# A hybrid decoder step: queries and softmax scores moved within the scan's filler work, transposes a turn later, constants loaded first

**Profile.** The page is one execution under the profiler, slowest core; times in us unless marked ns, Lnnn a source line. Parts: engine busy times, 40 slices in busy tenths (PEclk is TensorE's granted clock), DMA queues, the critical chain, the costliest instruction groups (busy, mean ns, idle before and its releaser), DMA issues.

```text
span 2360.1 us, 36838 instructions; the slowest of 8 cores (2346.3 to 2360.1 us)
## 1 busy us (share of the span) xinstructions
PE 1935.2 (82%) x12066; PEld 933.8 (40%) x12066; DVE 974.2 (41%) x2139; ACT 905.9 (38%) x2029; POOL 398.0 (17%) x514
## 2 busy tenths in 40 slices
PE   3698857868789974787999986688999986689897
PEld 2354423323334442343444443343344443344453
DVE  3233646312214265643326266553335245552312
ACT  2343554202306454522326444431345545441211
POOL 0001323100000132301211133221120043120000
PEclk9899979988999996998999997899999998799999
DMA  7768645899994442355666353257565322125332
GB/s 169 175 155 184 152 115 123 213 216 227 212 234 150 134 117 63 101 188 195 233 217 207 112 136 90 55 148 265 190 241 181 121 94 89 37 85 171 122 139 86
DMA packets 65049, 362.32 MB, mean 154 GB/s; under 512 B 7344, under 2 KB 8880, under 8 KB 37712
## 3 DMA queue, kind: packets, MB, share of 16 engines
q1 hardware_dynamic: 44960, 252.40, 31.0%
q0 software_dynamic: 19904, 107.55, 23.4%
HBM read 351.44 MB, written 82.93 MB: 184 GB/s over the span
## 4 chain that ended last, share of the span: by engine, by line
PE 61%; DMA 13%; ACT 9%; issue 8%; DVE 8%; POOL 1%; DVEq 0%; SPq 0%; ACTq 0%; POOLq 0%
PE ps L630 28%; PE ps L908 5%; DMA WR<-wpk 5%; PE ps L719 4%; PE ps L858 4%; PE ps L875 3%; PE ps L701 3%; DMA wsc<-WR 3%; ACT Ltt L1194 3%; DMA MCt<-nrm_bc 2%; DVE yb L1377 2%; ACT ynbt L1069 1%; PE ps L635 1%; DMA cons<-consts 1%; PE ps L885 1%
## 5 line engine op out<-in xcount | busy, mean ns | idle before, releaser
L630 PE MATMUL ps<-G,WR 128*128 128x512 bf16 (+1 forms) x4032 | 949.2, 386 | 43.0 <-DMA WR<-wpk 25.9
L630 PEld LDWEIGHTS ps<-G,WR 128*128 128x128 bf16 x4032 | 384.6, 99 | 484.9 <-issue 99.0
L1377 DVE TENSOR_TENSOR MCt<-Ltt,MCt 128x512 bf16<-128x512 bf16 x128 | 111.9, 875 | 198.3 <-ACT Ltt L1194 198.2
L1194 ACT ACTIVATE Ltt<-ps,nbi 128x128 bf16<-128x128 f32 x512 | 146.5, 373 | 115.7 <-PE ps L747 114.0
L908 PE MATMUL ps<-WR,HB 128*128 128x512 bf16 x704 | 158.8, 386 | 14.0 <-DMA WR<-wpk 12.1
L1377 DVE TENSOR_TENSOR HB<-sA,ps 128x512 bf16<-128x512 f32 x88 | 60.5, 687 | 264.0 <-PE ps L630 211.8
L1383 DVE SCALAR_TENSOR_TENSOR sA<-sA,ps 128x512 f32<-128x512 f32 x96 | 65.9, 687 | 218.9 <-PE ps L875 139.4
L1298 ACT ACTIVATE sA<-ps 128x512 f32<-128x512 f32 x88 | 52.6, 597 | 200.8 <-PE ps L630 200.7
L858 PE MATMUL ps<-G,WR 128*128 128x512 bf16 x512 | 128.3, 396 | 0.9 <-DVE X L1383 0.9
L781 PE MATMUL ps<-cstb,ynbt 128*128 128x128 bf16 x256 | 26.3, 229 | 110.7 <-ACT ynbt L1069 110.7
L875 PE MATMUL ps<-YN,WR 128*128 128x512 bf16 x512 | 116.9, 382 | 0.0
(11 more groups left out here) (249 smaller groups left out, 2720.6 us busy)
## 6 DMA issues: line engine op xcount, KB each, us to landing
WR<-wsc SPq DMA_DIRECT2D x105, 1024.0 KB, 5.5
WR<-wpk POOLq DMA_DIRECT2D x39, 1024.0 KB, 11.8
WR<-wsc SPq DMA_DIRECT2D x48, 768.0 KB, 4.9
wsc<-WR SPq DMA_DIRECT2D x35, 1024.0 KB, 11.0
WR<-wpk POOLq DMA_DIRECT2D x16, 768.0 KB, 10.2
wsc<-WR SPq DMA_DIRECT2D x16, 768.0 KB, 8.1
G<-st_ssmT POOLq DMA_DIRECT2D x11, 1024.0 KB, 7.9
sssmT<-G POOLq DMA_DIRECT2D x11, 1024.0 KB, 6.7
```

Of the source, the lines that this page charges most:

```text
L630: ins = pe.eng.matmul(bank[:, 0:cn], w3[:, k, c0:c0 + 128], G1[:, k, 0:cn], start=k == 0, stop=k == 7)
L1194: ins = act.eng.activation(out=Lt[n % 3][:, hh, :], in_=BANK[step][:, hh * 128:(hh + 1) * 128], func=AF.Exp, bias=nbi[:, h0 + hh:h0 + hh + 1])
L1377: return dve.eng.tensor_tensor(out=out, in0=in0, in1=in1, op=op)
```

**Old kernel.**

| | before |
|---|---|
| time, median of 3 runs (lowest to highest) | 2505.46 us (2368.98 to 2618.74) |
| profiled execution, its time | 2361.66 us |
| its span, slowest core (all cores) | 2360.1 us (2346.3 to 2360.1) |
| granted clock, mean of each core | 0.926 to 0.932 |
| TensorE busy | 1935.2 us, 82% |
| VectorE busy | 974.2 us, 41% |
| ScalarE busy | 905.9 us, 38% |
| GpSimd busy | 398.0 us, 17% |
| DMA | 362.32 MB, 154 GB/s |
| a projection's matmul (line 630), mean | 386 ns, eight to a projection |

**Reference program.**

```python
def mixer_block(xn, mem_k, mem_v, ...):
    sc_b, sc_c, sc_x, z, xbc, dt_raw, q, gates = split(xn @ w_in)
    conv_u, sc_new = causal_depthwise_conv(sc_c * sc_x, sc_hist, sc_conv_w)   # branch A, width 3
    y_a = (sc_b * conv_u) @ w_sc_out
    xbc_c = silu(causal_depthwise_conv(xbc, ssm_hist, ssm_conv_w) + ssm_conv_b)  # branch B, width 4
    xs, bm, cm = split(xbc_c)
    y_ssd, ssm_new = ssd_chunked(xs, dt, a, bm, cm, s0)                       # 32 heads x 64, state 128, chunk 128
    y_ssd = (y_ssd + ssm_d * xs) * silu(z)
    y_b = group_rmsnorm(y_ssd, ssm_norm_w, 4) @ w_ssm_out
    scores = einsum(q, mem_k) * 256 ** -0.5                                   # branch C, 4 heads, 256 memory tokens
    y_c = einsum(softmax(scores), mem_v) @ w_attn_o
    g_a, g_b, g_c = split(sigmoid(gates))
    return (g_a * y_a + g_b * y_b + g_c * y_c) @ w_merge_o

x = x + mixer_block(rmsnorm(x), ...)
x = x + swiglu(rmsnorm(x))           # then a final rmsnorm
```

**Modification.**

- The filler of the scan begins with two blocks of branch A, then the eight queries; each of the eight scores and its transposes are placed among the other six blocks of branch A. The weights' order follows.
- ScalarE's scaling of a pair (now step ynb) stays at lag 6, the transposes S4 go to lag 7 and S5 to lag 8; the scan has 39 turns.
- The constants are the first load. The diagonals for branch A are built after the memory values. Memory keys and values leave through eight staging areas (four in ostg, four in G3) instead of two.
- In the merge, the first norm turn comes after the third row block instead of the second; the others are spread with the first units of the samples' states, which start two steps earlier; the states take their slots by another rule.

```diff
@@ -64,6 +64,9 @@
 DSPLIT = ((0, 8), (8, 7), (15, 7))
 PLAN, WTOT = slab_plan()
 TILE_SLABS = [k for k in PLAN if k[0] not in ("mk", "mv", "dt")]
+
+_q = TILE_SLABS.index(("q", 0))
+TILE_SLABS[_q:_q + 4] = [("A", 0), ("A", 1), ("q", 0), ("q", 1)]
 MEM_SLABS = [k for k in PLAN if k[0] in ("mk", "mv")]
...
@@ -75,27 +78,35 @@
 
 
 
-    NP, NU = 16, 38
-    fill = []
-    for c in range(8):
-        fill += [(("A1", c), 8), (("A2", c), 8), (("A4", c), 8)]
+    NP, NU = 16, 39
+
+    def branch_a(c):
+        o = [(("A1", c), 8), (("A2", c), 8), (("A4", c), 8)]
         if t == 0:
-            fill.append((("s_A", c), 4))
+            o.append((("s_A", c), 4))
         if c:
-            fill.append((("A3", c - 1), 3))
-    fill.append((("A3", 7), 3))
-    if t == 0:
-        fill.append((("s_va",), 0))
+            o.append((("A3", c - 1), 3))
+        return o
+
+    fill = branch_a(0) + branch_a(1)
     for b in range(8):
         fill.append((("q", b), 8))
         if t == 0 and b % 4 == 3:
             fill.append((("s_q", b // 4), 6))
     its = [(j, hp) for j in range(4) for hp in range(2)]
-    for n, it in enumerate(its):
-        fill.append((("sc",) + it, 4))
-        if n:
-            fill.append((("pT",) + its[n - 1], 2))
-    fill.append((("pT",) + its[-1], 2))
+    sc = [(("sc",) + it, 4) for it in its]
+    pT = [(("pT",) + it, 2) for it in its]
+    n = 0
+    for s in [s for c in range(2, 8) for s in branch_a(c)] + [(("A3", 7), 3)]:
+        fill.append(s)
+        if s[0][0][0] == "A":
+            if n % 3 == 0 and n // 3 < 8:
+                fill.append(sc[n // 3])
+            elif n % 3 == 2 and n // 3 < 8:
+                fill.append(pT[n // 3])
+            n += 1
+    if t == 0:
+        fill.append((("s_va",), 0))
     fill += [(("av", h, d), 2) for h in range(4) for d in range(2)]
     for blk in range(8):
         for n in range(2):
@@ -115,7 +126,7 @@
     total = sum(n for _, n in fill)
     out, due, done, at = [("CB", 0)], 0.0, 0, 0
     for u in range(NU):
-        for lag, kind in ((7, "S5"), (6, "S4"), (5, "S3"), (4, "S2"), (3, "SU")):
+        for lag, kind in ((8, "S5"), (7, "S4"), (6, "ynb"), (5, "S3"), (4, "S2"), (3, "SU")):
             p = u - lag
             if p % 2 == 0 and 0 <= p < 2 * NP:
                 out.append((kind, p // 2))
@@ -177,7 +188,7 @@
         if t == 0 and 4 <= c < 9:
             o.append(("s_dt", c - 3))
         if t >= 2:
-            o += state_units(t - 2).get(22 + c, [])
+            o += state_units(t - 2).get(24 + c, [])
         if t in (1, 2) and c == 14:
             o.append(("s_kv", t))
         if t == NT - 1 and c == 2:
@@ -215,6 +226,8 @@
             o.append(("s_p", {2: 1, 5: 2}[blk]))
         if t in (1, 2) and blk == 1:
             o.append(("s_w", t, 0))
+        if t in (1, 2) and blk == 6:
+            o.append(("s_dec", 8 * (t - 1)))
     o.append(("ldx", t, 1))
     if t in (1, 2):
         o.append(("s_w", t, 1))
@@ -224,22 +237,23 @@
         o += [("mg", t, cbk, j) for cbk in range(2)] + norm_rows("ffn", t, (j,))
         if j == 0 and t == NT - 1:
             o.append(("s_m",))
-        if j == 1:
+        if j == 1 and t == NT - 1:
+            o += norm_rows("sffn", 0, (0,))
+        if j == 2:
             o += norm_turn("ffn", t, (0,))
-            if t == NT - 1:
-                o += norm_rows("sffn", 0, (0,))
+    o += norm_turn("ffn", t, (1,))
     if t == NT - 1:
-        o += norm_turn("ffn", t, (1,)) + norm_turn("sffn", 0, (0,)) + norm_turn("ffn", t, (2, 3))
-    else:
-        o += norm_turn("ffn", t, (1, 2, 3))
-    if t in (1, 2):
-        o.append(("s_dec", 8 * (t - 1)))
+        o += norm_turn("sffn", 0, (0,))
+    for j in (2, 3):
+        if t in (1, 2):
+            o += state_units(t - 1)[j - 2]
+        o += norm_turn("ffn", t, (j,))
     for fb in range(22):
         o += [("fg", t, fb), ("fu", t, fb)]
         if t == NT - 1 and fb % 2:
             o.append(("s_gu", fb // 2))
         if t in (1, 2):
-            o += state_units(t - 1).get(fb, [])
+            o += state_units(t - 1).get(fb + 2, [])
         if t + 1 < NT and 9 <= fb < 21:
             o += norm_rows("mix", t + 1, range(4))[fb - 9:fb - 8]
     o.append(("dn", t, 0))
...
@@ -316,6 +330,16 @@
     if k == "dn":
         return [(step[1], ("d", step[2], q)) for q in range(3)]
     return []
+
+
+def st_slot(b):
+
+    return b % 8 % 3
+
+
+def st_turn(b):
+
+    return sum(1 for k in range(b + 1) if st_slot(k) == st_slot(b))
 
 
 def fap(ap, dims, off=0):
...
@@ -582,13 +606,17 @@
 
     def states_out(w, k):
 
-        return 16 * sum(1 for b in range(8 * w) if b % 3 == k)
+        return 16 * sum(1 for b in range(8 * w) if st_slot(b) == k)
...
+
+    def mem_stage(k):
+
+        return at[k] if k < 4 else G3f[:, (k - 4) * 512:(k - 3) * 512]
 
     def block3(w, q):
         return w[:, q * 1024:(q + 1) * 1024].rearrange("p (k c) -> p k c", k=8)
@@ -1123,10 +1151,7 @@
                 n = cbk * 2 + mc
                 k = n + 4 * (kind == "mv")
                 act.wait_ge(S("mem_mm"), k + 1)
-                act.wait_ge(S("yo%d" % (k % 2)), 16 * (k // 2))
-                if kind == "mv":
-                    act.wait_ge(S("Vb"), n - 1)
-                copy(ostg[k % 2][:, 0:512], BANK[step][:, :]).then_inc(S("mem_cp"), 1)
+                copy(mem_stage(k), BANK[step][:, :]).then_inc(S("mem_cp"), 1)
             elif kind == "dt":
                 t = step[1]
                 act.wait_ge(S("dt_n"), t + 1)
@@ -1206,7 +1231,7 @@
                 act.wait_ge(S("yb"), n + 1)
                 act.wait_ge(S("yT_mm"), n - 1)
                 act.eng.activation(out=ynb[i], in_=yb[i][:], func=AF.Square, scale=512 ** -0.5, accum_out=gst[:, i:i + 1]).then_inc(S("gsq"), 1)
-            elif kind == "S4":
+            elif kind == "ynb":
                 _, t, p = step
                 n = t * 16 + p
                 i = n % 2
@@ -1230,6 +1255,7 @@
                 n = t * 8 + c
                 act.wait_ge(S("a1_mm"), n + 1)
                 act.wait_ge(S("yo0"), 16 * (4 + 2 * t))
+                act.wait_ge(S("yo1"), 16 * (4 + 2 * t))
                 act.wait_ge(S("Vb"), 4)
                 act.wait_ge(S("u"), n - 1)
                 copy(at[c % 2], BANK[step][:, :]).then_inc(S("a1_ev"), 1)
@@ -1237,6 +1263,7 @@
                 _, t, c = step
                 n = t * 8 + c
                 act.wait_ge(S("a4_mm"), n + 1)
+                act.wait_ge(S("yo0"), 16 * (4 + 2 * t))
                 act.wait_ge(S("yo1"), 16 * (4 + 2 * t))
                 act.wait_ge(S("g2"), n - 1)
                 copy(at[2 + c % 2], BANK[step][:, :]).then_inc(S("a4_ev"), 1)
...
@@ -1410,8 +1437,6 @@
         chain(ts(abc[:], abc[:], -1.0, ALU.mult))
         tt(E32[:], ident_b[0:32, 0:NSB], ident_b[0:32, NSB:2 * NSB], ALU.add).then_inc(S("E32"), 1)
         dve.wait_ge(S("cld"), 16)
-        for c in range(8):
-            diag(dgA[:, c], scw[:, c, :], 3)
         for step in ORDER:
             kind = step[0]
             if kind == "nxm":
@@ -1441,7 +1466,10 @@
             elif kind == "mv":
                 _, cbk, mc = step
                 dve.wait_ge(S("mem_cp"), 4 + cbk * 2 + mc + 1)
-                dve.eng.tensor_copy(Vb[:, mc, cbk * 512:(cbk + 1) * 512], ostg[mc][:, 0:512]).then_inc(S("Vb"), 1)
+                dve.eng.tensor_copy(Vb[:, mc, cbk * 512:(cbk + 1) * 512], mem_stage(4 + cbk * 2 + mc)).then_inc(S("Vb"), 1)
+                if step == ("mv", 1, 1):
+                    for c in range(8):
+                        diag(dgA[:, c], scw[:, c, :], 3)
             elif kind == "dt":
                 t = step[1]
                 dve.wait_ge(S("dt_mm"), t + 1)
@@ -1649,6 +1677,8 @@
                     chain(tt(xbcT, xbcT, tp1, ALU.add))
                 milestone(tt(xbcT, xbcT, fap(cb[:, 0:1], [[1, 24], [0, 16]]), ALU.add))
             elif kind == "s_tok":
+                for i in range(2):
+                    dve.wait_ge(S("yo%d" % i), 64)
                 dve.wait_ge(S("s_act"), V_ACT["xbc"])
                 dve.eng.tensor_copy(Bc0, xbcT[:, 16:20, :])
                 dve.eng.tensor_copy(Cc0, xbcT[:, 20:24, :])
...
@@ -1893,13 +1923,13 @@
             sp.wait_ge(S("w_st%d" % (i % NSLOT)), 16 * stored(i - NSLOT, i % NSLOT))
             eng.dma_start(out=WR[i % NSLOT][:, 0:PLAN[name][1]], in_=scratch(name)).then_inc(loaded(i)[0], 16)
 
+        load(cons[:], cons_in, "cld")
         load(cstf, cst[:, :, :], "cst_ld")
         for j in range(2):
             load(X[:, j, :], memin[j * 128:(j + 1) * 128, :], "x_ld%d" % j)
         load_nrm(0)
         for j in range(4):
             load_xn(0, j)
-        load(cons[:], cons_in, "cld")
         load(xs0, xs_in, "xs_ld")
         next_nrm("mem", 0, "nxm", 2)
         load(hsB.rearrange("p k c t -> p (k c t)"), hsB_in, "hs_ld")
@@ -1934,7 +1964,7 @@
                 k = n + 4 * (kind == "mv")
                 sp.wait_ge(S("mem_cp"), k + 1)
                 out = pmk if kind == "mk" else pmv
```

(30 more changed lines are left out.)

**Estimate beforehand.** TensorE, busy 82% of the span, was taken as the bound, with its idle time winnable. Scans 138, start 20 and merge 12 us made 170 us off the profiled 2361.7 us: 2192 us, range 2120 to 2290 us.

**After the run.** Faster: a run takes 0.7% less time than it did.

The changed kernel takes 2352.71 us in the median of its runs; against the runs of the kernel before, taken beside it, the ratio is 0.993 (95% interval 0.9912 to 0.9949), so 0.7% came off. The profiled execution has a span of 2349.6 us on its slowest core, which here is core 2. In some runs of either kernel the time is some per cent longer (2449.05 to 2507.0 us in three of the seven runs after, in which the cores of one die show a granted clock of 0.83 to 0.87; 2505.46 and 2618.74 us before), and the ratio leaves those out.

The account below looks back on a forecast made before the run.

Parts of the forecast that it names:

- the 138 us counted for the scans: Scans: 70% of the 198 us that pair and softmax transposes wait was taken as gone, 138 us.
- One half of the step: Scans: pair transposes, put a turn (about 6 us) after ScalarE's scaling, were to lose most of their 110.7 us wait.
- the other half: Scans: two branch A projections, about 6 us, between score and transposes were to hide most of the 87.2 us softmax wait.
- a possible bonus of clock: Scans: a denser scan may keep more of the clock; no size was counted.
- the forecast's slower rival: Scans: 32 scores each hold TensorE 7.0 us, pair transposes still wait; 224 us replace 87, about 2465 us; slower 0.04.
- 20 us were counted: Start: constants, memory stores and diagonals off the path, weights still on a busy DMA; 20 us gain.
- The constants and the stores: Start: constants arriving at 31.3 us and 28.6 us of memory key and value stores were to leave the path.
- the 4 us of diagonals: Start: 4 us of diagonals were to be taken off the path.
- 12 us were counted: Merge: of the 16.6 us its turns wait for their first norm, 12 us were counted as gain.

**Why the prediction was wrong.**

A gain of 7% was forecast (2192 us) and one of 0.7% measured (2352.7 us).

**The step that failed is the 138 us counted for the scans** (the stretch of each tile from the last z product to the last output projection of branches A and C), 70% of two waits of TensorE, 110.7 us of pair transposes and 87.2 us of softmax transposes. The four scans gained nothing, 960.9 us against 961.0. One half of the step was right: moved a turn behind ScalarE's scaling, the pair transposes wait 0.9 us, and with them put back into the old turn the changed kernel is slower, 1.017 of the kernel before instead of 0.993.

**The main cause of the small gain is the other half: spreading the scores made the softmax's wait longer instead of hiding it, 133.9 us instead of 87.2.** It was reasoned that two projections, 6 us, between a score and its transposes cover the softmax. (In half of the cases one of the two steps is branch A's convolution, three matmuls instead of eight.) But each engine works the common list in order, and VectorE's normalisation stood in the step of the transposes. TensorE therefore arrives at a step that VectorE can only begin when it has done its share of all steps ahead of it. Among branch A's blocks that share is larger: in the third scan VectorE works 26.69 us in the stretch of the eight scores in a block, about 3.3 us from one score to the next, and 56.06 us in the stretch that holds seven of them spread, about 8 us.

More distance does not change that: with the transposes and the normalisation both two steps of branch A later the wait was 142.6 us, and the time 0.9984 of the kernel before. With the transposes as late and the normalisation left where it was, an own step ahead of them, the wait was 11.0 us, the scans took 880.1 us and the kernel 2272.8 us, 0.9603 of the kernel before. These two kernels differ in nothing else. It is what the change itself did for the pair, by giving ScalarE's scaling a step ahead of the transposes; for the softmax it left the two together. The Trainium skill, "PSUM — Partial Sum Buffer", section "Engine vs sequencer instructions", states of the engines' queues: "ScalarE/VectorE/GpSimdE queues are strict FIFO." These two runs agree with it.

Part of the longer wait is the normalisation itself, which came to stand beside work of GpSimd more often: its 64 instructions took 29.2 us on a core instead of 19.5 (medians over the cores). It is not the cause: with transposes and normalisation both later they took 21.5 us, and the wait was no shorter.

**What idle time was won, the clock took.** A denser scan was named as a possible bonus of clock, and not counted. On the slowest core 28 of the 31 waits of the softmax's transposes were followed by the lower clock, as in the wait of 4.84 us after which eight matmuls took 3.62 us, where sixteen had taken that long just before. Before the change the lower clock fell on the block of scores, which has few large matmuls; spread, it fell on branch A's projections, in the third scan 39.52 us for 128 matmuls against 29.83. Over the four scans TensorE idled 22.5 us less and was busy 22.4 us longer with the same work. With the scores put back in one block, and nothing else, the kernel took 0.9806 of the time before, so the spread cost 1.2%.

**A wait that is removed does not come off whole.** With the scores in one block, too, the scans gained 31 us and not 110: TensorE came sooner to the state product (a pair's product with the running state), which waits for VectorE to have read the bank of the pair before in the same turn, and that wait rose from 15.4 to 64.5 us, the softmax's from 87.2 to 101.1. With the normalisation in a step of its own the scans gained 81 us of the 138; the state product's wait was then 69.0 us, and projections stood 29.8 us until ScalarE had read a score out of a bank that they share, the wait that the forecast's slower rival put at 7.0 us a score. Counting 70% of a wait as gain, with no look at what stands behind it, was too much. That the state product's wait could be removed in the same way wasn't tried.

**The start was sized right, in part by luck.** 20 us were counted, and the first dt product came 20.9 us earlier. The constants and the stores left the path as said, but the 4 us of diagonals, counted as off it, still stand on it from 60.8 us, and two loads of norm weights, 22.32 and 12.96 us, are on it now.

**The output projections of branch B lost 9.9 us, which was not foreseen**, 8.5 of them in the first tile (68.0 us instead of 59.5). There TensorE waits for weights that are still cast on the way, 16.1 us instead of 10.6 (medians over the cores), with a DMA share of 0.98 and 0.95 in the 95 and 92 us around that stage. It is not the price of the earlier start: with the pair transposes put back in the old turn the start was won as well (67.4 us) and the stage took 59.8 us, and with the softmax's normalisation in a step of its own the stage began 20 us earlier than in the changed kernel and took no longer (67.4 us). The loss goes with the later pair transposes; how stays open.

**The merges won nothing, where 12 us were counted: 128.7 us instead of 127.1.** The transposes of the normalised rows still wait 37 us in all (20.2, 11.4 and 5.4 us by buffer), as against 36 us before (16.6, 16.1 and 3.6). The wait that was read, of the first norm turn among the merge's products, did go, from 12.1 to 0.2 us (medians over the cores, four tiles), but those of the turns behind the products grew from 22.8 to 32.3 us.

**What to carry to other kernels.**

Where all engines walk one list of steps, put the last operation that another engine does for a product in a step of its own, ahead of the product; distance in the list hid nothing here while both stood in the same step. Before counting a wait of TensorE as gain, look for the next wait behind it, and for which matmuls run just after it, since the wait that moved here from small matmuls to large ones was paid for in idle time and in busy time. And count a stage with all that the next one waits for: a wait that is only pushed behind a stage's last product, as in the merges, is no gain.

**What the runs showed of the hardware.**

VectorE's normalisation of two 128x256 blocks took 2.01 us at 1395.94 and 0.48 us at 1384.26, in the same scan of the kernel after; beside the slow one GpSimd was working multiplications, beside the other it was idle (the slow one's line stands in the timeline above):

```profile
1384.26 0.48 DVE L1407 TENSOR_SCALAR sCt<-sCt,smx 128x256 bf16<-128x256 bf16 x2
...
1395.82 1.04 POOL L1835 TENSOR_TENSOR sB<-HB,cons 128x512 f32<-128x512 bf16 x1
...
1396.83 1.03 POOL L1810 TENSOR_TENSOR xddt<-HB,dsd 128x512 bf16<-128x512 bf16 x1
```

The Trainium skill, "SBUF — State Buffer", section "SBUF: two separate sides", states that VectorE in its faster modes and GpSimd share a pair of ports which one of them holds for a whole instruction. The two durations agree with that. So do all eight cores of the kernel after: of 512 such instructions (two to a normalisation) the 400 with no GpSimd instruction beside them took 272 to 289 ns, and the 112 with one a median of 958 ns, at most 3.4 us. In the wait shown 1.5 us lay in this; no run isolates the cause.
